# Two chunk recurrences: the work on the next chunk placed between the pieces of the state chain of the present one

**Profile.** How to read it: one execution, slowest core, us unless ns; L and a number is a source line. 1 busy time by engine, 2 the same in 40 slices (tenths; PEclk the granted TensorE clock), 3 DMA queues, 4 the chain that set the end, 5 groups by cost and what they waited for, 6 DMA issues and landing times. The chain is left out here.

```text
span 4409.3 us, 51396 instructions
## 1 busy us (share of the span) xinstructions
PE 3694.0 (84%) x21658; PEld 2755.8 (62%) x21658; DVE 1587.6 (36%) x2127; ACT 875.9 (20%) x1542; POOL 1135.6 (26%) x756
## 2 busy tenths in 40 slices
PE   5999967878846999978858999899758984699995
PEld 3778867777734788867736777687547863233332
DVE  4211244455543777742261333401532214111112
ACT  3232321111141111110021333300341002011110
POOL 2112234555511444423210000032123221222221
PEclk8899988888968999989978999899889996899998
DMA  8112252233131111121110000011011124799997
GB/s 336 50 72 91 80 160 77 74 82 94 48 124 57 48 50 50 48 76 38 34 67 15 10 10 6 10 53 43 19 34 43 38 76 198 293 369 374 383 376 283
DMA packets 317620, 483.88 MB, mean 110 GB/s; under 512 B 27209, under 2 KB 275809, under 8 KB 298617
## 3 DMA queue, kind: packets, MB, share of 16 engines
q1 hardware_dynamic: 294712, 432.92, 27.8%
q0 software_dynamic: 18944, 23.13, 1.5%
q10 hardware_dynamic: 3776, 25.17, 1.4%
HBM read 533.07 MB, written 75.99 MB: 138 GB/s over the span
## 5 line engine op out<-in xcount | busy, mean ns | idle before, releaser
L1312 PE MATMUL ps_ffn<-ffn_in_high,w_ffn_high 128*128 128x512 f32 x704 | 274.9, 391 | 32.4 <-POOL w_ffn_low L1296 32.0
L1312 PE MATMUL ps_ffn<-ffn_in_low,w_ffn_high 128*128 128x512 f32 x704 | 274.5, 390 | 0.0
L1312 PE MATMUL ps_ffn<-ffn_in_high,w_ffn_low 128*128 128x512 f32 x704 | 274.4, 390 | 0.0
L1426 DVE SCALAR_TENSOR_TENSOR acc<-grid,vec,acc 128x1024 f32<-128x1024 f32 x154 | 254.0, 1650 | 5.5
L2187 PE MATMUL mo_ps_h<-mo_w,mo_xT 128*64 128x512 f32 x1024 | 228.1, 598 | 2.3 <-DVE mo_xT L2373 2.3
L528 PE MATMUL pj_ps<-h_high,pj_w_high 128*128 128x512 f32 (+1 forms) x608 | 229.2, 377 | 0.0
L528 PE MATMUL pj_ps<-h_low,pj_w_high 128*128 128x512 f32 (+1 forms) x608 | 224.2, 369 | 0.0
L528 PE MATMUL pj_ps<-h_high,pj_w_low 128*128 128x512 f32 (+1 forms) x608 | 223.4, 367 | 0.0
L2378 DVE TENSOR_TENSOR mo_g<-mo_s,mo_ps_h 128x256 f32<-128x256 f32 x48 | 20.2, 421 | 498.6 <-ACT mo_s L2254 498.6
L1294 POOL CAST w_mla_high<-acc 128x1024 fp32r<-128x1024 f32 x16 | 18.5, 1156 | 632.7 <-DMA acc<-in_w_in_dram 528.3
L1312 PE MATMUL ps_wdown<-hidden_high,w_wdown_high 128*128 128x512 f32 x352 | 140.0, 398 | 46.4 <-POOL w_wdown_low L1296 46.4
(11 more groups left out here) (544 smaller groups left out, 8587.8 us busy)
## 6 DMA issues: line engine op xcount, KB each, us to landing
mo_w<-in_exp_w_dram SPq DMA_DIRECT2D x64, 2048.0 KB, 14.4
mo_w<-in_exp_w_dram SPq DMA_DIRECT2D x64, 1024.0 KB, 9.4
fr_ada<-in_w_ada_dram SPq DMA_DIRECT2D x12, 2048.0 KB, 15.3
tokp<-tok_scratch SPq DMA_DIRECT2D x20, 896.0 KB, 12.7
DT<-rows_scratch SPq DMA_DIRECT2D x20, 768.0 KB, 7.2
feat<-feat_scratch SPq DMA_DIRECT2D x20, 768.0 KB, 10.2
pj_w_raw<-in_w_proj_dram SPq DMA_DIRECT2D x28, 512.0 KB, 3.9
acc<-xT_scratch ACTq DMA_DIRECT2D x3, 4096.0 KB, 12.5
```

Of the source, the lines that this page charges most:

```text
L1312: last = nc.tensor.matmul(self.ps[b % sets][:, c, 0:width], rounded(w[:, k, :]), rounded(x[:, k, at:at + width]), start=(k == 0 and j == 0 ...
L1426: link(nc.vector.scalar_tensor_tensor(out, shifted, weight, out, ALU.mult, ALU.add))
```

**Starting point.**

- time, median of 3 runs: 4419.35 us (4411.15 to 4425.55)
- profiled execution, its own time: 4411.05 us
- profiled execution, span: 4409.3 us
- granted TensorE clock, mean of the span: 0.897
- busy share of the span: PE 84%, PEld 62%, DVE 36%, ACT 20%, POOL 26%

**Task.**

```python
def gated_delta_chunked(q, k, v, g, beta, S0):
    kk = einsum('bhnid,bhnjd->bhnij', k * beta, k) * decay
    sol = triangular_solve(kk, rhs, lower=True, unit_diagonal=True)
    ...
    def step(S, inp):                       # one chunk after the other
        v_new = u_c - w_c @ S
        o_c = qd_c @ S + qk_c @ v_new
        S = S * gl_c + kd_c.T @ v_new
        return S, o_c

def ssd_chunked(x, dt, A, Bm, Cm, h0):
    cb = einsum('bnigs,bnjgs->bnijg', Cc, Bc)
    y_diag = einsum('bnijg,bnijgr,bnjgrp->bnigrp', cb, seg, dt * xc)
    ...
    def step(h, inp):
        st, dc = inp
        return h * dc + st, h
    y_off = einsum('bnigs,bngrps,bnigr->bnigrp', Cc, h_in, exp(cum))
```

**Patch.** A step of the state chain and the preparation of the next chunk (products, decays, matrix, transposition, five levels of the inverse) are now issued in turns on every engine; the preparation of chunk 0 stands ahead of the loop. Feature and number tiles have three buffers in place of two, ANT and QKT two in place of one; several tiles are overwritten in place (v_tok takes R, x_tok takes xdt, k_tok takes kd, tmp takes Z). X and XT lie in one tile, and one VectorE addition updates both from one PSUM bank. To make room, the two triangular constant matrices are no longer kept: they are loaded to a tile that ends with the projections, by a DMA of their own.

```diff
     def _(pe):
-        for s in range(STEPS):
-            for d in DIRS:
-                pe.wait_ge(sem[d].loaded[j], 64 * (s // 2 + 1))
-                if s >= 1:
-                    pe.wait_ge(sem[d].step_done, s)
-                ... k·k, k·q, b·c, k·S
-            ... turn, five levels (left, right), solve, across, correct
-            for d in DIRS:
-                ... q·S, WT·xdt, then QKT·vnew and kd·vnew in turns
-            for d in DIRS:
-                pe.wait_ge(sem[d].state_done, s + 1)
-                ... c·H, b·xde
+        ... products, group_products, turn, levels 1 to 5 of step 0
+        for s in range(STEPS):        # each line: for d in DIRS; s+1 only if more
+            from_state(s, d)          # k·S
+            products(s + 1, d)        # k·k, k·q
+            solve(s, d)
+            group_products(s + 1, d)  # b·c
+            across(s)                 # ANT·vnew, the directions in turns head by head
+            correct(s)                # XT·Z, likewise
+            turn(s + 1, d)
+            to_state(s, d)            # k·vnew, q·S
+            left(s + 1, d, 1)
+            inside(s, d)              # QKT·vnew
+            right(s + 1, d, 1)
+            inside_groups(s, d)       # WT·x
+            left(s + 1, d, 2), right(s + 1, d, 2)
+            from_groups(s, d)         # c·H
+            left(s + 1, d, 3)
+            to_groups(s, d)           # b·xde
+            right(s + 1, d, 3), left and right of levels 4 and 5
     def _(act):
...
-                if s + 1 < STEPS:
-                    decays(s + 1)
-                for d in DIRS:
-                    act.wait_ge(sem[d].y_done, s + 1)
-                    act.wait_ge(sem[d].mixed_done, 2 * s + 2)
-                    nc.scalar.activation(buf[d].vnew[:, :], bank[d][0][:, :], ACT.Copy)
+            raw(s + 1, d)             # QKT<-bank
+            copy(vnew, bank[d][3])    # waits for y_done alone
+            group_raw(s + 1, d)       # BC<-bank
+            copy(Z, bank[d][2])
+            decays(s + 2, d)
     def _(pool):
-            ... xdt, kd, xde (after step_done), XT, mixed, keptS, keptH, masked(s + 1)
+            first_inverse(s + 1, d)   # after ant_done(s+1) and v_done(s)
+            kept_groups(s, d), masked(s + 2, d), kept_state(s + 1, d)
+            mixed(s + 1, d), right_sides(s + 1, d)
     def _(dve):
+        ... matrix, first_inverse, levels 1 to 5 of step 0
+        for s in range(STEPS):
+            right_side(s, d); matrix(s + 1, d); corrected(s, d)
+            first_inverse(s + 1, d); state(s, d); between(s + 1, d, 1)
+            out_from_state(s, d); out_inside(s, d); grown(s + 1, d, 1)
+            out_groups(s, d); between and grown of level 2
+            from_groups(s, d); between(s + 1, d, 3); groups(s, d)
+            grown(s + 1, d, 3), between and grown of levels 4 and 5

     def grown(s, d, level):
-        tt(B.X[:, :], B.X[:, :], bank[d][1][:, 0:GH * SP], ALU.add)
-        tt(B.XT[:, :], B.XT[:, :], bank[d][2][:, 0:GH * SP], ALU.add).then_inc(sem[d].x_done, 1)
+        tt(B.XX[:, :], B.XX[:, :], bank[d][1][:, :], ALU.add).then_inc(sem[d].x_done, 1)
```

More of the change, by code:

```diff
@@ L843, in __init__ @@
[L843 to L846, removed]
+        self.QKT = [tile(f"QKT{d}{j}", GW) for j in range(2)]
+        self.ANT = [tile(f"ANT{d}{j}", GW) for j in range(2)]
+        self.BC, self.WT = tile(f"BC{d}", SG * P), tile(f"WT{d}", 2 * GW)
+        self.XX, self.Pm = tile(f"XX{d}", 2 * GH * SP), tile(f"Pm{d}", GH * SP)
@@ L847, in __init__ @@
+        self.X, self.XT = self.XX[:, 0:GH * SP], self.XX[:, GH * SP:2 * GH * SP]
+        self.vnew, self.xde = tile(f"vnew{d}", GW), tile(f"xde{d}", GW)
         self.S, self.H = tile(f"S{d}", GW), tile(f"H{d}", GW)
@@ L849, in __init__ @@
         self.tmp = tile(f"tmp{d}", GW)
+        self.Z = self.tmp
 LEVELS = 6
@@ L909, in _, with products @@
                 mm = nc.tensor.matmul
-                pe.wait_ge(zeroed, 1)
+                def products(s, d):
+                    feat_loaded(pe, s, d)
+                    if s >= 1:
+                        pe.wait_ge(sem[d].x_done, s * LEVELS)
+                    for h in range(GH):
+                        mm(hd(bank[d][0], h), k(s, d, h), k(s, d, h), start=True, stop=True)
+                        last = mm(hd(bank[d][1], h), k(s, d, h), q(s, d, h), start=True, stop=True)
+                    last.then_inc(sem[d].prods_done, 1)
@@ new lines, in group_products, with turn @@
+                def group_products(s, d):
+                    pe.wait_ge(sem[d].raw_copied, s + 1)
+                    for g in range(SG):
+                        last = mm(hd(bank[d][1], g), bT(s, d, g), cT(s, d, g), start=True, stop=True)
+                    last.then_inc(sem[d].prods_done, 1)
+                def turn(s, d):
+                    pe.wait_ge(sem[d].ant_done, s + 1)
+                    for h in range(GH):
+                        last = nc.tensor.transpose(hd(bank[d][0], h), hd(buf[d].ANT[s % 2], h), S.ident)
+                    last.then_inc(sem[d].p_done, 1)
@@ new lines, in from_state, with solve @@
+                def from_state(s, d):
+                    feat_loaded(pe, s, d)
+                    if s >= 1:
+                        pe.wait_ge(sem[d].state_done, s)
+                        pe.wait_ge(sem[d].off_taken, s)
+                    for h in range(GH):
+                        last = mm(hd(bank[d][2], h), k(s, d, h), hd(buf[d].S, h), start=True, stop=True)
+                    last.then_inc(sem[d].ks_done, 1)
+                def solve(s, d):
+                    pe.wait_ge(sem[d].x_done, (s + 1) * LEVELS)
+                    pe.wait_ge(sem[d].r_done, s + 1)
+                    if s >= 1:
+                        pe.wait_ge(sem[d].step_done, s)
+                    for h in range(GH):
+                        for a in range(2):
+                            last = mm(hd(bank[d][3], h)[HALVES[a], :], block_of(buf[d].XT, h, a), hd(v_tok(s, d), h)[HALVES[a], :],
+                                      start=True, stop=True)
+                    last.then_inc(sem[d].y_done, 1)
@@ new lines, in across @@
+                def across(s):
+                    for d in DIRS:
+                        pe.wait_ge(sem[d].y_copied, s + 1)
+                    for h in range(GH):
+                        for d in DIRS:
+                            B, first, second = buf[d], later[1 - d], later[d]
+                            last = mm(hd(bank[d][2], h)[second, :], hd(B.ANT[s % 2], h)[first, second], hd(B.vnew, h)[first, :],
+                                      start=True, stop=True)
+                            if h == GH - 1:
+                                last.then_inc(sem[d].z_done, 1)
@@ new lines, in correct @@
+                def correct(s):
+                    for d in DIRS:
+                        pe.wait_ge(sem[d].z_copied, s + 1)
+                    for h in range(GH):
+                        for d in DIRS:
+                            B, second = buf[d], later[d]
+                            last = mm(hd(bank[d][3], h)[second, :], block_of(B.XT, h, 1 - d), hd(B.Z, h)[second, :], start=True, stop=True)
+                            if h == GH - 1:
+                                last.then_inc(sem[d].v_done, 1)
@@ new lines, in to_state @@
+                def to_state(s, d):
+                    pe.wait_ge(sem[d].pool_done, 3 * s + 3)
+                    pe.wait_ge(sem[d].vnew_done, s + 1)
+                    for h in range(GH):
+                        mm(hd(bank[d][2], h), hd(k_tok(s, d), h), hd(buf[d].vnew, h), start=True, stop=True)
+                    for h in range(GH):
+                        last = mm(hd(bank[d][3], h), q(s, d, h), hd(buf[d].S, h), start=True, stop=True)
+                    last.then_inc(sem[d].new_done, 1)
@@ new lines, in inside, with inside_groups @@
+                def inside(s, d):
+                    pe.wait_ge(sem[d].mixed_done, 2 * s + 2)
+                    pe.wait_ge(sem[d].state_done, s + 1)
+                    for h in range(GH):
+                        last = mm(hd(bank[d][2], h), hd(buf[d].QKT[s % 2], h), hd(buf[d].vnew, h), start=True, stop=True)
+                    last.then_inc(sem[d].out_ready, 1)
+                def inside_groups(s, d):
+                    pe.wait_ge(sem[d].qs_taken, s + 1)
+                    for h in range(SH):
+                        last = mm(bank[d][3][:, h * SP:(h + 1) * SP], hd(buf[d].WT, h), x_tok(s, d)[:, h * SP:(h + 1) * SP], start=True, stop=True)
+                    last.then_inc(sem[d].yx_ready, 1)
@@ new lines, in from_groups, with to_groups @@
+                def from_groups(s, d):
+                    pe.wait_ge(sem[d].out_taken, s + 1)
+                    for g in range(SG):
+                        half = slice(g * 256, (g + 1) * 256)
+                        last = mm(bank[d][2][:, half], cT(s, d, g), buf[d].H[:, half], start=True, stop=True)
+                    last.then_inc(sem[d].off_ready, 1)
```

(221 more changed lines are left out.)

330 lines of the change are left out of this document (158 added, 172 removed).

**Outcome.** The kernel now needs 2.3% less time.

| | before | after |
|---|---|---|
| time, median | 4415.25 us (4 runs) | 4313.03 us (4 runs, 4311.01 to 4313.75) |
| ratio | 1 | 0.9765 (95% interval 0.9745 to 0.9785) |
| profiled execution, span | 4409.3 us | 4310.9 us |
| last update of H (end of the stage's chain) | 1215.0 us | 1117.4 us |
| mean granted clock of the span | 0.897 | 0.905 |

The kernel is 102 us faster. The spans differ by 98.4 us, and the last update of H comes 97.6 us earlier, so the time was won inside the recurrences. Up to 600 us PE is busy for 529.8 us before and 528.8 after; from 1223 us to the end before and from 1125 us after, 3186 and 3185 us pass with 2691 us of PE work in both.

What follows compares the result with a forecast made beforehand. The prediction took PE's latency, not work, to bound the ten chunk steps: 10 us less a step (idle 13 to about 6 us, 3 us by the clock), nine steps, 90 us, so 4330 us, range 4275 to 4390 us.

Steps and rivals of the forecast that it cites:

- What bounds the stage: latency on TensorE, not work: In a chunk step no engine is full; PE (TensorE), busy 47.0 of 60 us, is nearest, its missing 13 us latency.
- The waits for H and vnew go, 8.3 us a step: In each step, PE's waits of 2.1 us for H and 6.2 us for vnew should go, 8.3 us together.
- Idle time falls from 13 to about 6 us: PE's idle time in a chunk step falls from 13 to about 6 us as the waits for H and vnew go.
- the handovers that the prediction counted at 6 us: About 6 us a step stay in PE's fixed order; across, correct and levels 4 and 5 have little beside them.
- The clock gives back 3 us of 6: Fewer pauses keep PE's clock up, winning 3 us of the 6 or so that half clock costs in a step.
- Nine steps gain, the first preparation and the last chain do not: Of ten chunk steps nine gain 10 us each; first preparation and last chain, together one old step, stay uncovered.
- The constants' separate load costs nothing: Loading the constants by a separate DMA costs nothing that shows.
- The other side: handovers of two chains that add up: Engines work in order, so handovers add up: 15 us idle, 61 us steps, about 4440 us; chance of slower 0.03.

**Why the prediction was right, and where its reasons were not.**

The measured 4313.0 us lie in the forecast range of 4275 to 4390 us, 17 us below the forecast 4330 us: 102 us were won where about 90 were expected. Part of that closeness is luck: two errors in the idle time, told below, nearly cancelled.

**The main cause of the outcome.** ScalarE takes its work in order, and in the kernel before 24 exponentials of the next chunk, which had to wait for GpSimd's masks, stood in front of the copy to vnew that the state chain needed. TensorE waited for it, 5.0 us a step in the mean and 6.2 us at most in the steady part, and ran mostly at half clock after it (a mean of 0.60 over 9 us). Moving those exponentials behind the copies in the old kernel, and nothing else, won 81 us (4333.8 us). Putting them back in front of the copy in the changed kernel cost 71 of its 102 us (4383.7 us). All the rest of the rewrite, the alternating order that it is named for together with its buffers and its joined addition, was worth 31 us with the exponentials in front and 21 us with them behind.

**What bounds the stage: latency on TensorE, not work.** This held. The same matmuls took 48.6 us a step instead of 59.7 us, in the mean of the steady steps.

**The waits for H and vnew go, 8.3 us a step.** Both went: between 686 and 1046 us no matmul waits for the copy to vnew or for H. In the kernel before, the two had come to 7.0 us in the mean of six steps; 8.3 us was one step. But the cause was half named. The prediction blamed the exponentials and GpSimd's mixing together; with the copy still waiting for the mixing, and only the exponentials moved, the wait was gone. And it laid the gain to the next chunk's matmuls filling the waits; with the exponentials in front of the copy the alternating order left a wait of 5.6 us a step for vnew, for TensorE reaches the next chunk's pieces only behind the matmuls that wait.

**Idle time falls from 13 to about 6 us.** It fell from 12.1 to 6.3 us. The number was right by luck and its place was wrong. The prediction put the rest at across, correct and levels 4 and 5. About half of it, 3.3 us, was a wait that the change made: it set VectorE's addition of tmp to acc beside GpSimd's masks, which held it for 3.64 us a piece. Cutting each mask into three instructions left 2.9 us idle a step, so the handovers that the prediction counted at 6 us cost half of that, and took 41 us more off (4271.9 us). The rewrite had thus won more than it showed, and given it back there: with the mask in three it stands 62 us below the old kernel with its exponentials moved, not 21 (whether the old kernel would gain by the cut too wasn't tried).

**The clock gives back 3 us of 6.** This was near, and beside it a term was missing. Busy time for the same instructions fell by 5.4 us a step, at a granted clock of 0.93 instead of 0.86. Of that, 1.7 us are not the clock: across and correct, issued in turns between the two directions, overlap, and take 2.2 us of TensorE's time where they take 3.9 us at full clock in the old order. An estimate from these numbers leaves 3.7 us for the clock, where the prediction had 3. With the mask in three the clock is full and a step's busy time 40.0 us, which makes what half clock had cost in a step of the kernel before about 5.9 us (47.6 less 40.0 less 1.7), near the prediction's 6.

**Nine steps gain, the first preparation and the last chain do not.** The count held. From the first update of H to the last, nine steps took 520.2 us before and 416.5 us after (second direction), 11.5 us less each where the prediction had 10: 11.1 us in the mean of the first eight, and 15.1 us in the last, in which the changed kernel has no next chunk to prepare. The first update came 6.2 us later than before (701.0 against 694.8 us); by the program, part of the second chunk's preparation now stands in front of it. That leaves 97.5 us by which the stage ended earlier.

**The constants' separate load costs nothing.** It held: to 600 us the two profiles show the same work, and the stage starts at the same time.

**The other side: handovers of two chains that add up.** This did not come about. Even with the exponentials put back in front of vnew, where most of the gain is gone, the kernel took 4384 us and not 4440, and idle time was about 10.6 us a step (an estimate from its busy share and its mean step of 56.3 us), below the 12.1 us of the kernel before and the 15 us of this rival.

**What to carry to other kernels.**

Before two chains are woven together, look at what stands in front of the handover on the small engines: an engine with 20 us of idle time can still be late if its queue has early work for the next chunk, itself waiting, ahead of the copy that the chain needs now. One move of that work may bring most of what a rewrite brings. After weaving, look for instructions whose duration has changed: here the length of single GpSimd instructions, more than GpSimd's load, set how late VectorE came.

**What the runs showed of the hardware.**

- A VectorE addition with both inputs in SBUF was held to the end of the GpSimd instruction beside it: 3.64 us instead of 0.69 us beside masks of 1536 columns, 1.3 us (median) beside masks of 512. With the masks moved to the end of GpSimd's order a subtraction was held longer than one instruction, 4.51 us, until the mask and the two multiplications behind it had ended. Additions with one input in PSUM kept their 0.69 us beside the masks. The Trainium skill, page SBUF — State Buffer, section "SBUF: two separate sides", describes an exclusive lock on a port pair that the two engines share, held for a whole instruction and not split by bandwidth; the traces agree on the lock and on its not being split, with the numbers just given; the 4.51 us show that a held instruction does not always get its turn after the first one.
- One wait of 3.3 us was followed by a stretch of 6 us at a granted clock of 0.53, and the 6.2 us wait of the kernel before by 9 us at 0.60. With all waits of TensorE at 1.4 us or less in the steady part, but for one of 2.6 us, the clock stayed at 1.00 for 360 us; in the old kernel with the exponentials moved, with 2.1 us for H in each step and up to 2.7 us elsewhere, it was 0.94. The Trainium skill, page TensorE: Matmul & The Clock Gate, section "What's actually happening", says that the gate follows how busy the engine has been; the traces agree, with those clocks.
- Matmuls of the two directions, on different blocks of 64 rows and 64 columns, started 0.01 us apart and overlapped when issued in turns: 32 of them took 2.2 us, against 3.1 us issued one direction after the other, both at full clock.
- TensorE stood still for up to 5.0 us between two matmuls of one group, with nothing in the profile that it waited for, while the loads kept the DMA engines 87% busy; in the 6 us after that gap they were full too, and TensorE did not stand still. With the loads moved beside other work, two such gaps were left in the levels, of 1.4 and 0.8 us. That these are instructions arriving late behind the loads is only argued.
